# Three high-part buffers, a split lead of two chunks and a seventh raw slot in a two-layer encoder trunk

**Profile.** One profiled execution on the slowest core, in us unless ns is written; L12 is line 12 of the kernel. 1 busy time (PEld: TensorE's weight loads), 2 busy tenths in 40 slices (PEclk: granted clock), 3 DMA queues, 4 the chain that ended last, 5 costly groups with the idle time before them and its releaser, 6 DMA issues.

```text
span 497.4 us, 6710 instructions; the slowest of 8 cores (495.5 to 497.4 us)
## 1 busy us (share of the span) xinstructions
PE 461.4 (93%) x2216; PEld 364.8 (73%) x2216; DVE 374.3 (75%) x370; ACT 311.8 (63%) x388; POOL 18.6 (4%) x37
## 2 busy tenths in 40 slices
PE   1799999999999999999999999999976999999984
PEld 1588888888899899897788888844455567877762
DVE  2779655655476777957999987428987789999994
ACT  3554358533442647839977866319818679989872
POOL 0006200000000000000000000000300000000001
PEclk9999999999999999999999999999987699999999
DMA  7994069322394434999999999989987999999940
GB/s 221 317 320 172 2 215 327 134 86 84 104 315 175 146 109 159 328 334 345 348 341 346 341 325 344 337 306 291 304 287 225 307 318 334 341 292 342 344 161 21
DMA packets 17953, 126.18 MB, mean 254 GB/s; under 512 B 1984, under 2 KB 2112, under 8 KB 3072
## 3 DMA queue, kind: packets, MB, share of 16 engines
q1 hardware_dynamic: 17920, 125.76, 75.6%
HBM read 125.49 MB, written 0.26 MB: 253 GB/s over the span
## 4 chain that ended last, share of the span: by engine, by line
PE 65%; issue 12%; DVE 10%; ACT 9%; DMA 3%; SPq 0%; DVEq 0%; ACTq 0%
PE ps L1306 17%; PE ps L1308 17%; PE ps L1307 16%; ACT wH L527 5%; DMA xrow<-xw 3%; PE ps L1459 2%; PE ps L1619 2%; DVE rows_dve L1155 2%; PE ps L1689 2%; DVE lo_more L871 2%; DVE wL L871 1%; PE ps L1415 1%; PE ps L1326 1%; PE ps L1312 1%; PE ps L1313 1%
## 5 line engine op out<-in xcount | busy, mean ns | idle before, releaser
L871 DVE TENSOR_TENSOR wL<-raw,wH 128x2048 fp32r<-128x2048 f32 x61 | 138.6, 2288 | 17.1 <-ACT wH L527 17.1
L527 ACT ACTIVATE wH<-raw 128x2048 fp32r<-128x2048 f32 x61 | 116.4, 1916 | 23.5 <-DMA raw<-weights 11.5
L871 DVE TENSOR_TENSOR lo_more<-raw_more,wH 128x2048 fp32r<-128x2048 f32 x41 | 93.2, 2286 | 5.2 <-ACT wH L527 5.2
L527 ACT ACTIVATE wH<-raw_more 128x2048 fp32r<-128x2048 f32 x41 | 78.3, 1916 | 9.9 <-DMA raw_more<-weights 5.9
L1306 PE MATMUL ps<-wH,hnH 128*128 128x512 f32 x96 | 38.4, 400 | 0.1
L1307 PE MATMUL ps<-wH,hnL 128*128 128x512 f32 x96 | 37.4, 389 | 0.0
L1312 PE MATMUL ps<-wH,hf 128*128 128x512 f32 x88 | 35.9, 408 | 0.9 <-DVE hf L903 0.2
L1306 PE MATMUL ps<-wH,hfH 128*128 128x512 f32 x88 | 35.3, 401 | 0.4 <-DVE wL L871 0.3
L1307 PE MATMUL ps<-wH,hfL 128*128 128x512 f32 x88 | 34.3, 390 | 0.0
L1619 PE MATMUL ps<-raw,hn 128*128 128x512 f32 x72 | 32.1, 595 | 1.2 <-DVE hn L896 1.2
L1308 PE MATMUL ps<-wL,hnH 128*128 128x512 f32 x84 | 32.8, 391 | 0.0
(11 more groups left out here) (287 smaller groups left out, 968.0 us busy)
## 6 DMA issues: line engine op xcount, KB each, us to landing
raw<-weights SPq DMA_DIRECT2D x72, 1024.0 KB, 11.9
raw_more<-weights SPq DMA_DIRECT2D x42, 1024.0 KB, 13.6
bias_rows<-rows SPq DMA_DIRECT2D x2, 1024.0 KB, 18.4
xrow<-xw SPq DMA_DIRECT2D x3, 512.0 KB, 14.6
mrow<-mem SPq DMA_DIRECT2D x1, 1024.0 KB, 22.8
x<-xw SPq DMA_DIRECT2D x1, 512.0 KB, 5.2
fin_row<-rows SPq DMA_DIRECT2D x1, 512.0 KB, 18.1
out<-res SPq DMA_DIRECT2D x1, 256.0 KB, 3.0
```

The costliest lines, as they stand in the source:

```text
L527: A(wH[:, i % HI, :], raw_slots[SLOT[n]], ACT.Copy).then_inc(hi_ready, 1)
L871: V.tensor_tensor(lo_slots[SLOT[n]], raw_slots[SLOT[n]], wH[:, i % HI, :].bitcast(F32), ALU.subtract).then_inc(lo_ready, 1)
```

**Old kernel.**

| what | value |
|---|---|
| time, median of 3 runs | 499.14 us (498.89 to 499.54) |
| the profiled execution | 498.98 us |
| its span on the slowest core | 497.4 us |
| TensorE busy | 461.4 us (93%) |
| VectorE busy | 374.3 us (75%) |
| ScalarE busy | 311.8 us (63%) |
| DMA moved | 126.18 MB, mean 254 GB/s |
| granted TensorE clock, mean of a core | 0.977 to 0.981 |

**Computes.**

```
for layer in range(2):
    hn = rmsnorm(x, norm_mix_g[layer])
    proj = hn @ w_in + b_in
    m_out = hgrn2_mixer(...) if layer == 0 else conv_mixer(...)
    x_out = cross_attn(proj[..., -512:], rmsnorm(mem, mem_g) @ xattn_w_kv[layer])
    x = x + concat(m_out, x_out) @ w_out[layer]                 # 1536 x 1024
    hn = rmsnorm(x, norm_ffn_g[layer])
    gu = hn @ ffn_w_gu[layer]                                   # 1024 x 5632
    x = x + (silu(gu[..., :2816]) * gu[..., 2816:]) @ ffn_w_down[layer]
return rmsnorm(x, final_norm_g)
```

**Modification.** There are three wH buffers instead of four, and the 8 KB per partition that this frees becomes a seventh raw slot of the ring. AHEAD goes from 3 to 2. The hand-placed splits that went with the fourth buffer are taken out, and the chunks at which the slots in dead tiles join the ring are moved on by one.

```
-RAW, HI = 6, 4
+RAW, HI = 7, 3
...
-AT_ROW0 = FIRST["conv"] + 14
-AT_BIAS = FIRST["conv"] + 18
-AT_MEM = FIRST["conv"] + 20
-AT_ROW2 = FIRST["conv"] + 22
-AT_ROW1 = FIRST["conv"] + 23
-AT_KEY = FIRST["conv"] + 24
+AT_ROW0 = FIRST["conv"] + 15
+AT_BIAS = FIRST["conv"] + 19
+AT_MEM = FIRST["conv"] + 21
+AT_ROW2 = FIRST["conv"] + 23
+AT_ROW1 = FIRST["conv"] + 24
+AT_KEY = FIRST["conv"] + 25
...
-AHEAD = 3
+AHEAD = 2
...
# ScalarE, behind the norms of the first tiles; VectorE loses its lo(2) likewise
             norm_hi(2)
-            hi(2)
             norm_hi(3)
...
# ScalarE and VectorE, layer 0's down projection
-            for c in range(NB - 2):
+            for c in range(NB - 1):
                 ahead(FIRST["down0"] + c)
...
# ScalarE, ahead of layer 1's output projection; VectorE loses its lo(FIRST["out1"] + 4) likewise
-            hi(FIRST["out1"] + 4)
             for c in range(2, 6):
                 ahead(FIRST["out1"] + c)
             evacuate()
```

**After the run.** Slower: a run takes 2.4% more time than it did.

| kernel | median of its runs | ratio to before, 95% interval | mean span of its undisturbed cores |
|---|---|---|---|
| before | 499.04 us (6 runs) | | 496.3 us (54 cores) |
| changed | 510.58 us (6 runs) | 1.024 (1.0195 to 1.0286) | 506.3 us (42 cores) |

The kernel is 11.5 us slower. In some executions, of the kernel before too, pairs of cores run at a granted clock of 0.88 to 0.94 and take longer; the last column leaves such cores out and takes those at 0.96 or more. By this column the change costs 10.0 us. Its entry for before is from the seven runs of it beside the first three experiments.

What follows compares the result with a forecast made beforehand. The prediction took TensorE as full behind layer 0's norm and VectorE as setting the end. Its terms, 3.3 + 2.2 + 0.5 - 0.5 = 5.5 us over 499.1, gave 504.6 us, range 501.5 to 507.5.

Steps and rivals of the forecast that it cites:

- the lead's own terms: Losses from the shorter lead: 3.3 us at layer 0's feed-forward norm, 2.2 us at layer 1's, 0.5 us elsewhere.
- the 2.2 us for layer 1: Layer 1's feed-forward norm: one more low part behind it on a full VectorE, which sets the end, 2.2 us later.
- the 0.5 us of smaller lags: Where VectorE comes late to the q and out0 chunks: perhaps 0.5 us lost together.
- Layer 0's norm: Layer 0's feed-forward norm: TensorE waits for gate/up chunk 0's low part until 225.6 instead of 222.3 us, 3.3 us lost.
- The slot: Seventh raw slot: each transfer starts a chunk earlier, credited with only 0.5 us gained.
- the rival: From 200 us on the weight stream is the limit; one chunk fetched earlier saves 3.1 us: 496 us; chance of faster 0.07.

Runs made afterwards that it cites:

- the first three experiments: Changed kernel without seventh slot, 509.90 us; before with lead of two alone, 508.59 us; changed with gate/up chunk 0 split ahead of layer 0's norm, 512.95 us.

**Why the prediction missed by half.**

The change gave the split one buffer less and let it run two chunks ahead of TensorE instead of three, for a seventh raw slot. Forecast were 5.5 us more (504.6 us, range 501.5 to 507.5); it took 510.58 us, 11.5 us more. The main cause is the shorter lead: with it alone, the four high-part buffers and the six raw slots kept, the kernel takes 508.59 us, 9.65 us over the runs of before beside it (8.3 of the 10.0 us by the mean span of undisturbed cores, those at a granted clock of 0.96 or more). Measured one by one, a lead of two in layer 0 alone costs 6.2 us and in layer 1 alone 3.5 us. The steps that failed are the sizes given to the lead's own terms, most of all the 2.2 us for layer 1, where 4.7 us were lost, and the 0.5 us of smaller lags, where 1.9 us were lost, and the fourth buffer's going, which was put at nothing and costs 1.9 us. Where nothing else is said, the delays below are means of the eight cores, the changed kernel's trace against the same cores before.

- **Layer 0's norm, forecast 3.3 us: right in mechanism, short by what follows.** The first gate/up chunk, once split ahead of the norm, is now split behind it, and TensorE waits for it 3.31 us. Not foreseen was that the clock is down behind this pause: matmuls 0.23 us apart then come 0.43 us apart from 228.3 to 231.3 us (granted clock 0.82 and 0.84 in the windows from 225 to 230 and 230 to 235 us, 1.00 in both before the change). Seven of them at 0.2 us more are 1.4 us. As a wait of 0.8 us for a hidden unit went in return, the stretch cost 3.9 us. With that one chunk split ahead of the norm again, the wait went, the clock stayed at 1.00, and the cores' mean span fell by 3.4 us.
- **Layer 1, forecast 2.2 us: the term that was sized too small.** One more low part (VectorE's half of a split) behind the norm, and its 2.2 us at the end, came as said: seven stand behind the last hidden unit instead of six, and down lost 2.4 us. But the step took VectorE's chain to be otherwise the same, since it was full before. It isn't: VectorE now waits for the first hidden unit's silu (0.64 us) and for a wH (0.61 us), and small gaps come in each pair of chunks. That adds 0.8 us at the norm, 0.7 us up to the first hidden unit and 0.8 us in gate/up, 4.7 us in all. With the lead of two in layer 1 alone, 4.6 us were lost from the copy of the mixer's output to the end, but only 3.5 us in time. The prediction overlooked a gain ahead of that copy as well: the low part that moved behind the norm is missing ahead of it, and from the low parts of the mixer's output to the copy that kernel takes 10.5 us where before takes 12.0 us. That its 3.5 us lie as near the forecast 2.2 us as they do is in part luck: two errors of opposite sign.
- **Smaller lags, forecast 0.5 us: 1.9 us by 216 us.** TensorE of the slowest core, against the slowest core before, goes from 0.4 us early at 41 us to 0.4 us late at 46 us and 1.2 us late at 72 us, and is 1.3 us late at 160 us. A wait of 0.49 us for a low part stands at each of the two steps, at a value chunk and at a query chunk, and each step is 0.7 to 0.8 us; the rest of the 1.9 us isn't placed. The prediction had named the query chunks and those of layer 0's output projection only.
- **The slot, forecast a gain of 0.5 us: nothing.** Without it the changed kernel takes 509.90 us, mean span 506.5 us against 506.3 us. The shorter split ends most of ScalarE's waiting for data by itself (17.4 us to 5.4 us), so the rival, a stream of weights that is the limit and gives 3.1 us for a chunk fetched earlier, fell too. A DMA share of 1.00, as in the kernel before from 450 to 475 us, says that transfers are under way all the time; it doesn't say that anybody waits for them.
- **The third buffer, no term at all: 1.9 us.** This is the difference in mean span between three and four buffers with a lead of two (506.5 and 504.6 us). ScalarE's waits for TensorE ahead of wH are 28.8 us with three buffers and 12.0 us with four, and on every core of the changed kernel TensorE waits 0.92 or 0.93 us for one low part of layer 1's output projection. Most of the cost lies in the stretch up to there: from the last gated unit of the convolution to the copy of the mixer's output, a lead of two with four buffers gains 2.4 us on before, the changed kernel only 0.8 us. The prediction had no term for it, and a later estimate from the waits in the trace, 4 us, was twice too high.
- **The slowest core.** The metric is the slowest of eight. In the changed kernel's profiled execution the spans lie between 503.8 and 507.6 us, before between 495.5 and 497.4 us. The spread comes from the end of the convolution, where TensorE pauses often: the eight cores of the changed kernel are 1.4 us apart at 366 us and 3.8 us apart at the copy of the mixer's output (2.0 us at both places before). In between core 1 made up 2.5 us on its own time before, and core 7 lost 0.8 us more. In the window from 395 to 400 us the first had a granted clock of 1.00 and the second 0.62. So the mean span rose by 10.0 us and the time by 11.5 us. Which core gets which clock there was not tried, and the gain of 1 to 3 us that some cores make in that stretch once they come later is not explained in full; how much of it is the low part that is missing there and how much the clock was not separated.

PSUM — Partial Sum Buffer of the Trainium skill (Engine vs sequencer instructions) has it that the queues of ScalarE and VectorE are strict first-in, first-out. The trace agrees: the split of the first gate/up chunk starts at 222.81 us, when the norm's high parts, ahead of it in ScalarE's program, are done, though its data and buffer were free before: with this split placed ahead of the norm, it ran from 214.59 us.

TensorE: Matmul & The Clock Gate of the Trainium skill (Part 1: The HAM clock gate) says that an idle stretch puts the array at 1.2 GHz and work brings it back to 2.4 GHz. The trace agrees, with matmuls 0.43 us apart behind the 3.31 us wait, from 228.3 us, and 0.23 us apart again from 231.7 us.

**What to carry to other kernels.**

A lead in a hand-ordered pipeline isn't one constant: at every place where the engines do something else, it is the number of pieces that stand ahead of that work. Before shortening it, list these places, and price each by what the consumer can run on meanwhile; here the stretches at and behind two norms lost 3.9 and 4.7 us. Count on both sides of the place: the piece that now comes behind it is missing ahead of it, and can give time back there. And before giving a buffer to a prefetch, ask whether the wait for data that it should shorten is still there once the rest of the change is made.

**What the runs showed of the hardware that was not expected.**

- A single wait of 3.31 us of a TensorE that was busy before and after is followed by a granted clock of 0.82 and 0.84 in the windows from 225 to 230 and from 230 to 235 us (on other cores 0.51 to 0.78 and 0.81 to 1.00), in matmuls of 0.63 us instead of 0.39 us. With waits of 0.30 to 0.67 us in its place the clock is 1.00 in both windows on all cores.
- The same instructions on eight cores, with delays that differ by 3 us at the start, leave the stretch from 366 to 406 us with 2.7 us gained to 0.8 us lost against before, and with different granted clocks in it; as the slowest core counts, such a stretch can add to a delay put ahead of it.
